# A width-31 depthwise convolution on TensorE in two position phases

**Profile.** One profiled execution on the slowest core, in us unless ns is written; L12 is line 12 of the kernel. 1 busy time (PEld: TensorE's weight loads), 2 busy tenths in 40 slices (PEclk: granted clock), 3 DMA queues, 4 the chain that ended last, 5 costly groups with the idle time before them and its releaser, 6 DMA issues.

```text
span 2105.0 us, 39351 instructions; the slowest of 8 cores (2099.0 to 2105.0 us)
## 1 busy us (share of the span) xinstructions
PE 2046.9 (97%) x13352; PEld 1011.7 (48%) x13352; DVE 1263.1 (60%) x2351; ACT 884.9 (42%) x1831; POOL 394.3 (19%) x534
## 2 busy tenths in 40 slices
PE   6999999999999999999999999999999999999998
PEld 2444444444444444444554555555545545455544
DVE  3557487724547487734755658884166375688823
ACT  3335255512344255542335336663133352466621
POOL 1000034410000034400000004442000000144410
PEclk9999999999999999999999999999999999999999
DMA  7754544434655544465996533334369554253343
GB/s 153 159 100 93 88 73 81 78 73 87 145 108 105 90 75 73 73 153 116 219 198 156 98 66 77 72 69 81 63 124 192 118 108 81 41 98 73 66 88 92
DMA packets 78627, 215.88 MB, mean 103 GB/s; under 512 B 10496, under 2 KB 28672, under 8 KB 78080
## 3 DMA queue, kind: packets, MB, share of 16 engines
q0 software_dynamic: 39456, 133.71, 36.8%
q1 hardware_dynamic: 34624, 71.29, 13.2%
q10 hardware_dynamic: 4352, 8.36, 1.3%
HBM read 284.79 MB, written 16.78 MB: 143 GB/s over the span
## 4 chain that ended last, share of the span: by engine, by line
PE 87%; DMA 6%; SPq 2%; DVE 2%; issue 1%; ACT 1%; POOL 0%; DVEq 0%; ACTq 0%; POOLq 0%
PE bank L523 32%; PE bank L707 31%; PE bank L750 15%; PE bank L597 5%; DMA shift<-aext 3%; PE bank L559 2%; DMA wslot<-w_in 2%; PE bank L512 2%; SPq L782 2%; DVE h L1064 1%; DMA lnab<-lns 0%; PE bank L614 0%; DMA x<-tokens 0%; ACT sq L798 0%; ACT sg L829 0%
## 5 line engine op out<-in xcount | busy, mean ns | idle before, releaser
L707 PE MATMUL bank<-h,wslot 128*128 128x512 bf16 x2816 | 615.9, 379 | 2.3 <-DVE acc L1372 2.3
L523 PE MATMUL bank<-h,wslot 128*128 128x510 bf16 (+1 forms) x2976 | 580.4, 347 | 6.4 <-DMA wslot<-w_in 4.1
L707 PEld LDWEIGHTS bank<-h,wslot 128*128 128x128 bf16 x2816 | 273.9, 98 | 326.7 <-issue 3.9
L523 PEld LDWEIGHTS bank<-h,wslot 128*128 128x128 bf16 x2976 | 267.7, 97 | 293.6 <-issue 18.0
L1372 DVE SCALAR_TENSOR_TENSOR accg<-bank,fw,accg 128x510 f32<-128x510 f32 (+1 forms) x440 | 294.2, 669 | 99.3 <-ACT accg L1017 99.0
L1470 POOL TENSOR_TENSOR act<-acc,gl 128x510 bf16<-128x510 f32 (+1 forms) x220 | 246.2, 1119 | 394.5 <-ACT gl L997 347.0
L1372 DVE SCALAR_TENSOR_TENSOR acc<-bank,fw,acc 128x510 f32<-128x510 f32 (+1 forms) x440 | 293.2, 666 | 11.1 <-ACT acc L1017 10.5
L750 PE MATMUL bank<-act,wslot 128*128 128x510 bf16 (+1 forms) x1496 | 295.3, 352 | 0.0
L798 ACT ACTIVATE sq<-x 128x510 bf16<-128x510 f32 (+1 forms) x181 | 99.4, 560 | 352.4 <-DVE x L1394 251.1
L829 ACT ACTIVATE sg<-bank 128x510 f32<-128x510 f32 (+1 forms) x240 | 125.7, 531 | 285.6 <-PE bank L523 219.8
L750 PEld LDWEIGHTS bank<-act,wslot 128*128 128x128 bf16 x1496 | 137.8, 98 | 139.3
(11 more groups left out here) (118 smaller groups left out, 1580.6 us busy)
## 6 DMA issues: line engine op xcount, KB each, us to landing
wslot<-w_up POOLq DMA_DIRECT2D x88, 512.0 KB, 6.0
wslot<-w_in POOLq DMA_DIRECT2D x80, 512.0 KB, 8.3
shift<-aext SPq DMA_DIRECT2D x64, 420.5 KB, 8.0
shift<-aext SPq DMA_DIRECT2D x64, 262.5 KB, 5.0
wslot<-w_down POOLq DMA_DIRECT2D x28, 512.0 KB, 7.1
wslot<-w_conv_out POOLq DMA_DIRECT2D x16, 512.0 KB, 8.0
wslot<-w_out POOLq DMA_DIRECT2D x16, 512.0 KB, 6.6
wslot<-w_down POOLq DMA_DIRECT2D x14, 384.0 KB, 8.4
```

Of the source, the lines that this page charges most:

```text
L523: ins = nc.tensor.matmul(K.bank[b][:, 0:t.n], lhsT=w[:, kc, 128 * cc:128 * (cc + 1)], rhs=src[:, kc, t.lo:t.lo + t.n], start=(kc == 0), st ...
L707: return nc.tensor.matmul(K.bank[b][:, 0:2 + t.n if one else 10 * NWIN], lhsT=w[:, kc, 128 * cc:128 * (cc + 1)], rhs=rhs, start=(kc == 0), ...
```

**Timings so far.**

- time, median of 3 runs: 2115.06 us (2109.85 to 2120.11)
- profiled execution: its own time: 2106.01 us
- profiled execution: span of the slowest core: 2105.0 us
- spans of the 8 cores: 2099.0 to 2105.0 us
- granted TensorE clock, each core: 0.996 to 0.997
- TensorE matmul busy: 2046.9 us (97%)
- VectorE busy: 1263.1 us (60%)
- ScalarE busy: 884.9 us (42%)
- GpSimd busy: 394.3 us (19%)
- DMA share, 1080 to 1210 us and 1560 to 1690 us (convolutions of group 1): 0.64 and 0.73
- queue 1 (SyncE and ScalarE copies): 34624 packets, 71.29 MB, 13.2% of 16 engines
- queue 0 (GpSimd loads): 39456 packets, 133.71 MB, 36.8%

**Reference program.**

```python
def causal_dwconv(u, prev, w):        # u (B,T,C), prev (B,K-1,C), w (K,C), K = 31
    ext = concat([prev, u], axis=1)
    y[t] = sum_k w[k] * ext[t + k]    # each channel by itself
    return y, ext[-(K - 1):]

def layer(...):
    h = rmsnorm(x, norm1_g)
    z = h @ w_in                       # za, zg, zp, gate_a, gate_b
    a = za * sigmoid(zg)
    a, new_conv = causal_dwconv(a, prev_conv, conv_dw)
    a = layernorm(a + conv_b, ln_g, ln_b)        # over the 1024 channels
    a = silu(a) @ w_conv_out
    p = multiscale_pool(zp, ...) @ w_pool * pool_scale
    x = x + (sigmoid(gate_a) * a + sigmoid(gate_b) * p) @ w_out
    ...                                # gated feed-forward block
```

**Modification.** The convolution now computes even and odd positions side by side. `aext` holds two planes, even and odd positions; a row of `shift` is one of 16 channels, 2 phases and 4 starts, in 8 blocks (`NQ`) of a chunk, and each matmul's 32 result rows are 16 channels x 2 output phases, over half as many columns; 4 matrices (`CJ`) cover the taps. The number of matmuls is the same. A chunk is copied into `shift` by 16 DMAs in place of 4: 8 from SyncE (even plane) and 8 from GpSimd (odd plane), whose issues stand among the weight loads. The result has channel and phase mixed over partitions, so ScalarE takes it out in two parts per tile, each with its bias, into a staging buffer, and issues two DMAs per chunk that regroup it into `cs`. Squares and sums of a chunk come after that, except for the last chunk, whose squares and sums are taken from the staging buffer with separate one-matrices for even and odd rows (`onesP`). In both groups the convolution now runs two chunks behind; the last one stands after the second mixing unit, and the sums and norm statistics one unit or more later than they did. `cs`, and what reads and writes it, keep the two phases as halves.

```diff
-CJ = 8
+CJ = 4
+NQ = 8
+PP = 15
+PS = 19
...
+def samples(p, G, lo, hi):
+
+    o = PP + G.pw // 2
+    if len(p.shape) == 2:
+        return p[:, o:o + NSEQ * PS].rearrange("p (s w) -> p s w", w=PS)[:, :, lo:hi]
+    return p[:, :, o:o + NSEQ * PS].rearrange("p h (s w) -> p h s w", w=PS)[:, :, :, lo:hi]
+
+
+def halves(b):
+
+    return b.rearrange("p (a m) -> p a m", a=2)
+
+
+def phased(cs, G, c, t):
+
+    return halves(cs[:, c, 0:G.tg])[:, :, t.lo // 2:(t.lo + t.n) // 2]
+
+
+def staged(K, G, c):
+
+    v = (K.hw if (c % 2 == 0 if G.first else c < NCH - 1) else K.sconv)[:].rearrange("p c n -> p (c n)")
+    o = 0 if v.shape[1] < 3000 else 2656
+    return halves(v[:, o:o + G.tg])
...
-STAT_HOOKS = {2: (2, 3), 3: (2, 4)}
-APPLY_HOOKS = {2: (6, 7, 8, 9, 10, 11, 12, 13, 14, 15, 16, 16, 17, 18, 19, 20),
-               3: (9, 10, 12, 13, 14, 15, 16, 18, 19, 20, 21, 22, 23, 24, 25, 26, 27, 27, 28, 28, 29, 29, 30, 30)}
+STAT_HOOKS = {2: (3, 4), 3: (4, 6)}
+APPLY_HOOKS = {2: (7, 8, 9, 10, 11, 12, 13, 14, 15, 15, 16, 16, 17, 18, 19, 20),
+               3: (10, 11, 12, 13, 14, 15, 16, 18, 19, 20, 21, 22, 23, 24, 25, 26, 27, 27, 28, 28, 29, 29, 30, 30)}
...
+LAST_CONV = 1
+LAST_SUMS = {2: {0: 5, 2: 6, 3: 7}, 3: {0: 5, 2: 6, 4: 7}}
...
                     pe.wait_ge(K.rin[c % 2], (g, l, c))
+                    pe.wait_ge(K.rinp[c % 2], (g, l, c))
                     for seg in t.segs:
-                        for j in range(CJ):
-                            for q in range(4):
-                                ins = nc.tensor.matmul(cols(K.bank[b][32 * q:32 * q + 32, :], seg), lhsT=w[:, 4 * j + q, :],
-                                                       rhs=ext(r[:, q, :], G, 30, seg, 4 * j), start=(j == 0), stop=(j == CJ - 1))
+                        for j, q in [(j, 4 * h + q) for h in (0, 1) for j in range(CJ) for q in range(4)]:
+                            o, n = (q // 4 * t.n + seg.pc) // 2, seg.n // 2
+                            out = K.bank[b][32 * (q % 4):32 * (q % 4) + 32, o:o + n]
+                            if seg.kind == "P":
+                                rhs = r[:, q, seg.lo // 2 + 4 * j:seg.lo // 2 + 4 * j + n]
+                            else:
+                                out, rhs = out.rearrange("p (s m) -> p s m", m=4), samples(r[:, q, :], G, 4 * j, 4 * j + 4)
+                            ins = nc.tensor.matmul(out, lhsT=w[:, NQ * j + q, :], rhs=rhs, start=(j == 0), stop=(j == CJ - 1))
                     ins.then_inc(S["cv"].hit(i), 1)
                     freed[b] = (S["cs"], i)
 
             def ln_sums(c):
 
+                if c == NCH - 1:
+                    pe.wait_ge(S["par"], "all")
                 if c == 0:
                     pe.wait_ge(*freed[6])
                     pe.wait_ge(*freed[7])
                 for t in G.tiles:
-                    pe.wait_ge(S["cs"], (g, l, c, t.idx))
                     pe.wait_ge(S["lsq"], (g, l, t.idx, c))
-                for half in (0, 1):
-                    for t in G.tiles[:2]:
-                        src = K.cs[:, c, t.lo:t.lo + t.n] if half == 0 else (K.sq + K.sqx)[sq_slot(K, ("ln", g, l, t.idx, c))][:, 0:t.n]
-                        o = 64 * half + 32 * t.idx
-                        ins = nc.tensor.matmul(K.bank[6][o:o + 32, 0:t.n], lhsT=K.onesD[:, 0:32], rhs=src,
-                                               start=(c == 0), stop=(c == NCH - 1))
+
...
+                ins = add([rows(6, 64 * half + 32 * t.idx, t, half) for half in (0, 1) for t in G.tiles[:2]])
                 for t in G.tiles[2:]:
-                    for half in (0, 1):
-                        src = K.cs[:, c, t.lo:t.lo + t.n] if half == 0 else (K.sq + K.sqx)[sq_slot(K, ("ln", g, l, t.idx, c))][:, 0:t.n]
-                        ins = nc.tensor.matmul(K.bank[7][64 * half:64 * half + 32, 0:t.n], lhsT=K.onesD[:, 0:32], rhs=src,
-                                               start=(c == 0), stop=(c == NCH - 1))
+                    ins = add([rows(7, 64 * half, t, half) for half in (0, 1)])
                 ins.then_inc(S["ls"].hit((g, l, c)), 1)
                 freed[6], freed[7] = (S["lna"], (g, l, 6)), (S["lna"], (g, l, 7 if G.nt > 2 else 6))
...
+                conv(c - 2)
                 if c > 2:
-                    ln_sums(sums_chunk(G, c))
-                for c2 in conv_chunks(G, c):
-                    conv(c2)
-                if c == 3 and close(G):
-                    ln_sums(1)
+                    ln_sums(c - 3)
...
-            if not close(G):
-                conv(6)
-                ln_sums(5)
-            else:
-                ln_sums(6)
+            conv(6)
             for u, (d, t) in enumerate(mix_units(G)):
                 i = (g, l, d, t.idx)
                 wg, wp = weight("gb", g, l, d // 2), weight("wp", g, l, d // 2)
...
-                if u == 0:
+                if u == LAST_CONV:
                     conv(7)
-                    if not close(G):
-                        ln_sums(6)
-                if u == 2:
-                    ln_sums(7)
+                if u in LAST_SUMS[G.nt]:
+                    ln_sums(LAST_SUMS[G.nt][u])
...
-                dense(b, wc, d % 2, K.cs, t, "wco", i)
+                for kc in range(8):
+                    ins = nc.tensor.matmul(halves(K.bank[b][:, 0:t.n]), lhsT=wc[:, kc, 128 * (d % 2):128 * (d % 2 + 1)],
+                                           rhs=phased(K.cs, G, kc, t), start=(kc == 0), stop=(kc == 7))
+                ins.then_inc(S["wco"].hit(i), 1)
...
-def shifted(queue, landed, key, K, G, c):
-
-    wid = 30 + G.pw + (NSEQ * 38 if G.has_s else 0)
-    for q in range(4):
-        queue.dma_start(out=K.shift[c % 2][:, q, 0:wid],
-                        in_=starts(K.aful[c % 2][32 * q:32 * q + 32, 0:wid])).then_inc(landed.hit(key), 16)
+def shifted(queue, landed, key, K, G, c, phases):
+
+    wid = PP + G.pw // 2 + (NSEQ * PS if G.has_s else 0) - 3
+    for h in phases:
+        for q in range(NQ):
+            queue.dma_start(out=K.shift[c % 2][64 * h:64 * h + 64, q, 0:wid],
+                            in_=starts(K.aext[c % 2][16 * q:16 * q + 16, h, 0:wid])).then_inc(landed.hit(key), 16)
...
             def conv_out(c):
+                v = staged(K, G, c)
+                if c > 1:
+                    act.wait_ge(K.cgr[c % 2], (g, l, c - 2))
+                if not G.first and 0 < c < NCH - 1:
+                    act.wait_ge(K.cgr[(c - 1) % 2], (g, l, c - 1))
                 for t in G.tiles:
                     i = (g, l, c, t.idx)
                     act.wait_ge(S["cv"], i)
-                    nc.scalar.activation(out=K.cs[:, c, t.lo:t.lo + t.n], in_=K.bank[bk.get(("cv",) + i, 0)][:, 0:t.n], func=AF.Identity,
-                                         bias=K.vecs[:, c, V_CB + l:V_CB + l + 1]).then_inc(S["cs"].hit(i), 1)
+                    for h in (0, 1):
+                        ins = nc.scalar.activation(out=v[:, h, t.lo // 2:(t.lo + t.n) // 2], in_=halves(K.bank[bk.get(("cv",) + i, 0)][:, 0:t.n])[:, h, :],
+                                                   func=AF.Identity, bias=K.vecs[:, c, V_CB + 2 * l + h:V_CB + 2 * l + h + 1])
+                    ins.then_inc(S["cs"].hit(i), 1)
+                act.wait_ge(S["cs"], (g, l, c, G.end))
+                for h in (0, 1):
+                    nc.scalar.dma_start(out=K.cs[64 * h:64 * h + 64, c, 0:G.tg], in_=v[:, h, :]).then_inc(K.cgr[c % 2].hit((g, l, c)), 16)
+
+            def squares(c):
+                if c < NCH - 1:
+                    act.wait_ge(K.cgr[c % 2], (g, l, c))
                 for t in G.tiles:
-                    square_c(c, t)
-
-            def square_c(c, t):
-                act.wait_ge(S["cs"], (g, l, c, t.idx))
-                square(("ln", g, l, t.idx, c), K.cs[:, c, t.lo:t.lo + t.n], t.n, "lsq")
+                    act.wait_ge(S["cs"], (g, l, c, t.idx))
+                    src = phased(K.cs, G, c, t) if c < NCH - 1 else staged(K, G, c)[:, :, t.lo // 2:(t.lo + t.n) // 2]
+                    square(("ln", g, l, t.idx, c), src, t.n, "lsq")
...
+                if c > 2:
+                    squares(c - 3)
+                conv_out(c - 2)
...
-            if not close(G):
-                conv_out(6)
+            squares(5)
+            conv_out(6)
             for u, (d, t) in enumerate(mix_units(G)):
                 gate("gb", "b", "sgb", "pm", (g, l, d, t.idx), t.n, half=True)
-                if u == 0:
+                if u == LAST_CONV:
                     conv_out(7)
+                    squares(6)
+                    squares(7)
                 ln_work()
...
+COPIES_AHEAD = {("za", 2): (0, 1), ("za", 3): (2, 3), ("gb", 3): (4, 5), ("wp", 2): (6, 7)}
...
+        if (kind, q) in COPIES_AHEAD:
+            for c in COPIES_AHEAD[kind, q]:
+                pool.wait_ge(S["fha"], (g, l, c))
+                if GROUPS[g].has_s:
+                    pool.wait_ge(S["fsa"], (g, l, c))
+                    if c == 1:
+                        pool.wait_ge(S["fsz"], (g, l, 6))
```

(75 more changed lines are left out.)

71 lines of the change are left out of this document (38 added, 33 removed).

**Effect.** New time over old: 1.0046, so close to no change.

The changed kernel took 2121.76 us (median of 17 runs, lowest 2117.66), the kernel before 2111.27 us beside it (median of 17, lowest 2104.47). The ratio is 1.0046, 95% interval 1.0033 to 1.0059: about 10 us slower. Medians here are over all executions, some of which are disturbed; ratios compare undisturbed ones alone, and where the two seem to disagree the ratio counts.

A forecast was written before the change was run, and what follows sets the result against it. TensorE, busy 2046.9 of 2105.0 us, was taken to set the end. 2115 - 49 (convolution) - 5 (copy waits) + 17 (16 of added waits, 1 of more sum matmuls) = 2078 us, range 2052 to 2106.

The forecast's parts named there:

- the added waits would come to little more than those taken away, 16 us against 5: TensorE's waits: late last-chunk copies and late last sums add 16 us together; waits for shifted copies fall by perhaps 5 us.
- A matmul of 255 columns costs about 36 ns, 49 us saved in all: Convolution on TensorE: halved columns save 2048 x 22 ns = 45 us, and some 4 us on the short forms.
- The waits for shifted copies fall by 5 us and rise by 8 us at the last chunk: Convolution: 9.0 us of copy waits fall by perhaps 5; chunk 7's late copy adds some 2 us in each of four passes.
- Inside the chunk loop there is time for a copy: Copies into shift: eight issues and a landing take about 11.7 us, and the loop leaves over 20 us.
- ScalarE makes the last sums 2 us late in each pass: End of each layer pass: two evictions per tile, two copy issues and squares of chunks 6 and 7 add 2 us.
- The regrouping copies are hidden by the chunk of delay: Copies from the staging buffer into cs: the chunk of delay hides them, so no time was added.
- GpSimd and ScalarE have idle time for the issues: Added copy issues on GpSimd and ScalarE fit in those engines' idle time, so no time was added.
- The way to slower that it named: Second group: doubled packets load DMA queues, TensorE waits 2 to 3 us in each of 32 chunks, some 80 us; slower 0.10.

The follow-up runs named there:

- the run with direct sums: Changed kernel with every chunk's squares and sums taken straight from the staging buffer, and sums ahead of the next convolution; ratio 1.0060 to the kernel before.

**Why the prediction was wrong.**

The prediction was 2078 us, with a range of 2052 to 2106 us; the kernel took 2121.8 us, 0.46% more than before.

**The main cause.** The saving on TensorE is real, and TensorE waited it away: the step that failed is that the added waits would come to little more than those taken away, 16 us against 5. The convolution's busy time fell from 138.1 to 86.9 us, 51.2 us; the waits of TensorE rose from 46.3 to 92.2 us (mean of the cores), and work that had not changed ran slower beside a lower granted clock, 7.7 us (mean of the cores) in the projections of `h` alone. Most of it is in the second group, where the stretch with the convolutions did not get shorter at all (154.7 and 152.4 us before, 154.4 and 156.8 us after) and TensorE waited another 2.4 and 10.8 us right ahead of its first convolution: what feeds TensorE there (copies into `shift`, the regrouping copies, the sample states, and its own instructions, with the DMA engines 0.93 busy in a part of it) comes later than TensorE can now take it. Two runs show it with a time. With the loads of the sample states put ahead of GpSimd's copies, nothing else changed, the kernel took 12 us less (ratio to before 0.9989, against 1.0046). With half of the copies of six of the eight chunks of the second group left out and TensorE's work kept, it took 17 us less (0.9966). The two were not run together. Shifting work on TensorE so that single waits went (last convolution two units later, third tile set apart, both with the states first) gained nothing by itself (1.0068, 1.0085, 1.0044): the next late arrival took the place of the one removed. With these three edits and the norm's sums taken from the staging buffer, so that TensorE need not wait for the regrouping copies, the kernel took 8 us less than the changed one and as long as the kernel before (1.0010).

Step by step:

- *A matmul of 255 columns costs about 36 ns, 49 us saved in all.* Right: 70.0 us / 2048 = 34.2 ns, 51.2 us in all, of which 1.8 us on the short forms where 4 us had been expected.
- *The waits for shifted copies fall by 5 us and rise by 8 us at the last chunk.* The place was right, the size was not: chunk 7's copy came 2.1 to 6.0 us late in the four passes (3.34, 2.07, 4.89, 5.95 us on the slowest core), not 2 us each, and the waits went from 9.0 to 18.4 us. In the second group the SyncE issues took up to 3.9 us each, where the sum took 0.68 us. *Inside the chunk loop there is time for a copy*: this failed too. In the second group's second pass the eight SyncE copies of chunk 0 took 12.38 us to issue, and some 20 us passed from the first issue to the last landing, where the sum had 11.7 us; the trace of the kernel before already had 6.27 us for four issues at that place. VectorE stood 15.09 us for these copies, and TensorE 10.16 us behind it.
- *ScalarE makes the last sums 2 us late in each pass.* 8 us expected, 14.0 us measured, and partly inside the loop. *The regrouping copies are hidden by the chunk of delay*: this failed. ScalarE squares a chunk ahead of taking the next one's convolution out of PSUM, and first waits for the regrouping copy; it stood 22.9 us for those copies, and at 540.89 us TensorE had waited 4.37 us behind it. With the sums taken directly from the staging buffer those waits vanished, and waits for instructions took their place.
- *GpSimd and ScalarE have idle time for the issues.* This step failed by its logic: an engine at 25% has time, but its queue is in order. The loads of the sample states stood behind 16 copies that wait for chunks 0 and 1, and went out at 1563.7 and not 1536.8 us. In the second group's first pass VectorE waited 9.0 us for them and TensorE 2.39 us; in the second pass they came 0.96 us behind the copies of chunk 0. With the loads put first, TensorE's waits for VectorE at the convolutions fell from 13.5 to 4.8 us (means of the cores).
- *What was not in the sum at all*: waits for instructions, 2.8 to 15.4 us as means of the cores, and the clock.
- *The way to slower that it named*, DMA queues overloaded by the packets so that copies are late in every chunk, at 2135 us (its own terms, 2078 and some 80, give 2158 us): the packets rose by 27% in all (78627 to 100137), not twofold, and TensorE waited for copies at the last chunk and once at the very first, and through VectorE at the start of the second group's passes. But the queues did matter, as the run with half the copies shows. The chances of 0.08 for a change within 0.5%, which is what came, and of 0.10 for slower were too small: every supplier had been priced by itself, and for none had it been asked whether it kept up with a TensorE that is 51 us faster.

What stays open: whether issues, packets or bytes of the copies cost the 17 us, since the run with half of them cut all three; whether the loads of the states held up the copies of chunk 0 in the DMA queues; and why results of the pooling, besides instructions, came late in the second group's first pass in the run with all four edits, which was 11 us longer there than before.

**What to carry to other kernels.**

A saving on the busiest engine is worth only what its suppliers can follow: before pricing it, list for the stretch every arrival that the engine meets (copies, loads, evictions, its instructions) and the slack of each, with the engine's own faster pace. When work is moved onto an idle engine's DMA queue, look at what stands behind it there; a load that the data path needs goes ahead of issues that wait for something. An engine that a wait is put down to may itself stand for a copy: follow the wait one step further before naming its cause. Where taking one wait away brings no time, other chains may be late at the same place, and cutting the load (here the copies) can show the price.

**What the runs showed of the hardware.**

**TensorE can run out of instructions.** The waits inside the third tile's convolution end when no data arrives. The DMA records have a queue for instructions (q8), with packets of 16384 bytes. The wait at 1595.21 to 1599.01 us of the changed kernel, in the timeline:

```profile
1594.32 0.89 PE L621 MATMUL bank<-shift,dcv 128*32 128x255 bf16 x56
...
1599.01 0.46 PE L621 MATMUL bank<-shift,dcv 128*32 128x64 bf16 x20 [3.80 <-issue]
```

and the DMA queues from 1590 to 1596 us, then from 1596.2 to 1597.8 us (packets, MB, share of 16 engines):

```profile
q0 software_dynamic: 384, 1.05, 69.9%
q1 hardware_dynamic: 384, 0.51, 30.2%
```

```profile
q0 software_dynamic: 98, 0.19, 42.7%
q1 hardware_dynamic: 291, 0.17, 40.7%
q8 instruction: 1, 0.02, 4.8%
```

Such a packet came within that second stretch, and TensorE went on 1.45 us after its end. The five waits put down to issue of over 1.5 us in the changed kernel (1.76 to 4.19 us) all ended 1.2 to 1.45 us after the end of such a packet in the trace's DMA records (slowest core; 33 waits on the eight cores, 1.2 to 1.7 us after); so did the nine of over 1.5 us in the run with direct sums (1.66 to 5.12 us), 1.35 to 1.6 us after. A convolution of the second group has 128 weight loads and 128 matmuls and lasts 2.5 us; with 80 and 80 the waits at it went from 14.5 to 0.8 us, though 3.1 us then stood at the projections, and with half of the copies left out from 14.5 to 9.4 us. The Trainium skill, page "Runtime: NRT & Kernel Launch", section "Instruction fetch mechanics", says that an engine's instructions are fetched in 16 KiB blocks of 256 while it runs, by a DMA queue of its own; the trace agrees, with its packets of 16384 bytes. The section calls the cost mostly hidden; here, in the changed kernel, it was up to 5.2 us at a time, and the measurement decides.

**A matmul on a quarter of TensorE doesn't halve with its columns.** 510 columns cost 58.3 ns, 255 cost 34.2 ns, 64 cost 19.3 ns without their waits (9.9 us / 512).

**A long wait costs more than itself.** Around the waits of 4.37, 10.16 and 4.19 us the granted clock of a 20 us window was 0.83, 0.77 and 0.83, behind one of 3.34 us it was 0.91; in the windows at the first three places it was 1.00 before the change. The two levels are 2.4 and 1.2 GHz, so 0.83 is a third of the window at the lower one. A convolution of the second group took 4.31 us behind the longest wait and 2.54 us elsewhere.

**The issue of a copy can take twice its median.** SyncE's issues of the changed kernel took 0.68 us in the median. Eight of them took 12.38 us from 1553.65 us on, with a DMA share of 0.82 in that time; in the kernel before, four at the same place took 6.27 us at a share of 0.65. So both kernels had some 1.5 us for each there, and twice the issues took twice the time. That the load on the DMA engines is the reason is not shown.
